# Hybrid encoder block: pooled channels read from PSUM, and low parts, divisions, weight splits and square sums in another order

**Profile.** How to read it: one execution, slowest core, us unless ns; L and a number is a source line. 1 busy time by engine, 2 the same in 40 slices (tenths; PEclk the granted TensorE clock), 3 DMA queues, 4 the chain that set the end, 5 groups by cost and what they waited for, 6 DMA issues and landing times.

```text
span 454.8 us, 7482 instructions; the slowest of 8 cores (449.3 to 454.8 us)
## 1 busy us (share of the span) xinstructions
PE 420.3 (92%) x2930; PEld 381.1 (84%) x2930; DVE 306.3 (67%) x444; ACT 258.9 (57%) x440; POOL 175.0 (38%) x134
## 2 busy tenths in 40 slices
PE   8897699697999999898699799999999999999994
PEld 7697698596776767665499799999999999999994
DVE  3787465468876698899999775555555655655542
ACT  3776778462987777699256554444444444444441
POOL 0047977832458677958243222112112112112101
PEclk9999699889999999999699899999999999999995
DMA  7999998200930000001145456665565556553002
GB/s 183 308 306 320 337 320 214 86 2 0 256 140 0 1 1 1 0 0 48 9 177 171 156 150 187 188 190 189 187 193 186 186 187 187 187 188 100 1 2 92
DMA packets 20647, 64.09 MB, mean 141 GB/s; under 512 B 2788, under 2 KB 3812, under 8 KB 19716
## 3 DMA queue, kind: packets, MB, share of 16 engines
q1 hardware_dynamic: 20612, 63.61, 44.9%
HBM read 62.55 MB, written 1.05 MB: 140 GB/s over the span
## 4 chain that ended last, share of the span: by engine, by line
PE 63%; DVE 13%; DMA 12%; ACT 3%; issue 3%; SPq 3%; POOL 2%; ACTq 0%; DVEq 0%; POOLq 0%
PE ps L71 15%; PE ps L73 15%; PE ps L72 15%; DMA ws_raw<-in_x_rest 10%; DVE p_lo L872 3%; PE ps L993 3%; PE ps L1047 2%; PE ps L1036 2%; PE ps L1037 2%; PE ps L1048 2%; PE ps L1049 2%; DMA ws_raw<-in_w_qu 2%; DVE rden L1360 2%; DVE o_sb L1364 1%; DVE rounded L1370 1%
## 5 line engine op out<-in xcount | busy, mean ns | idle before, releaser
L970 POOL TENSOR_TENSOR silu<-silu,rs 128x256 f32<-128x256 f32 x22 | 31.2, 1419 | 151.1 <-ACT silu L1301 151.1
L66 ACT ACTIVATE rounded<-ws_raw 128x1024 fp32r<-128x1024 f32 (+1 forms) x37 | 37.2, 1010 | 40.7 <-PE ps L73 26.5
L872 POOL TENSOR_TENSOR p_lo<-probs,p_hi 128x512 fp32r<-128x512 f32 (+1 forms) x31 | 43.4, 1407 | 26.2 <-ACT p_hi L66 25.4
L1195 ACT ACTIVATE probs<-ps 128x512 f32<-128x512 f32 (+1 forms) x68 | 40.6, 597 | 17.1 <-PE ps L1037 16.3
L575 POOL TENSOR_TENSOR x_lo<-ws_raw,rounded 128x1024 fp32r<-128x1024 f32 x14 | 33.9, 2450 | 35.9 <-ACT rounded L66 35.9
L66 ACT ACTIVATE p_hi<-probs 128x512 fp32r<-128x512 f32 (+1 forms) x68 | 42.3, 627 | 0.0
L872 DVE TENSOR_TENSOR p_lo<-probs,p_hi 128x512 fp32r<-128x512 f32 (+1 forms) x37 | 36.0, 982 | 7.5 <-ACT p_hi L66 7.4
L1047 PE MATMUL ps<-p_hi,v_hi 128*128 128x512 f32 (+1 forms) x68 | 28.9, 425 | 7.3 <-DVE p_lo L872 6.2
L1326 DVE TENSOR_REDUCE mx<-ps 128x1 f32<-128x1024 f32 x24 | 29.0, 1217 | 7.5 <-PE ps L993 7.3
L66 ACT ACTIVATE k_st<-ws_raw 128x1024 fp32r<-128x1024 f32 x19 | 20.1, 1057 | 24.6 <-PE ps L73 24.6
L71 PE MATMUL ps<-wkv_hi,rounded 128*128 128x256 f32 x112 | 32.9, 294 | 0.1
(11 more groups left out here) (273 smaller groups left out, 1533.9 us busy)
## 6 DMA issues: line engine op xcount, KB each, us to landing
ws_raw<-in_w_stream SPq DMA_DIRECT2D x74, 512.0 KB, 4.7
x_tok<-in_x_tok SPq DMA_DIRECT2D x16, 512.0 KB, 13.5
ws_raw<-in_x_rest SPq DMA_DIRECT2D x7, 1024.0 KB, 16.6
ws_raw<-in_w_qu SPq DMA_DIRECT2D x16, 256.0 KB, 8.5
x_own<-in_x_own SPq DMA_DIRECT2D x4, 288.0 KB, 7.9
q_raw<-in_w_kv SPq DMA_DIRECT2D x2, 512.0 KB, 11.2
rope<-in_rope SPq DMA_DIRECT2D x1, 896.0 KB, 10.8
out_x<-y_out SPq DMA_DIRECT2D x3, 256.0 KB, 2.0
```

The source lines that it names most:

```text
L66: return act.activation(hi, src, ACT.Copy, scale=scale)
L872: subtract(p_lo[0:r, n % RING, :], probs[0:r, n % P_RING, :], p_hi[0:r, n % RING, :].bitcast(F32), ALU.subtract).then_inc(pool_lo_done if ...
L970: pool.tensor_tensor(silu[:, f % 2, :], silu[:, f % 2, :], rs2[:], ALU.mult).then_inc(scaled_done, 1)
L1195: act.activation(probs[0:r, n % P_RING, :], ps[0:r, 4 + (g + kt) % 2, :], ACT.Exp, scale=SCALE).then_inc(exp_done, 1)
```

**Timings so far.**

| What | us |
|---|---|
| Median of 3 runs | 454.69 (453.53 to 454.82) |
| Profiled execution, its own time | 456.61 |
| Its span, slowest core | 454.8 (cores 449.3 to 454.8) |
| Busy: TensorE, VectorE, ScalarE, GpSimd | 420.3, 306.3, 258.9, 175.0 |
| p_lo on GpSimd, mean of one, 31 of them | 1.41 |
| p_lo on VectorE, mean of one, 37 of them | 0.98 |
| Exponential on ScalarE (128x512 from PSUM), mean of one | 0.60 |
| End of the last high part of the stream on ScalarE, timeline | 213.3 |
| Weight low part on VectorE (128x1024), mean of one | 1.22 |

**Reference program.**

```python
# x: 2048 tokens + 16 meta tokens, D_MODEL = 1024; 8 query heads, 2 key heads of 64; D_FF = 2816
h = rmsnorm(h_res, norm_mix[l])
proj = h @ w_in[l]                      # q (512), k (128), v (128), u (512)
...
attn = rmsnorm(gqa_bidirectional(q, k, v), attn_out_norm[l])
pool = rmsnorm(multiscale_pool(u, w_pool[l]), pool_scale[l])   # y = (window mean - u) @ w_pool, 4 groups of 128
mixed = jnp.concatenate([attn, pool], axis=-1)
h_res = h_res + mixed @ w_out[l]
h = rmsnorm(h_res, norm_ffn[l])
gu = h @ w_ffn_in[l]
h_res = h_res + (jax.nn.silu(gu[..., :D_FF]) * gu[..., D_FF:]) @ w_ffn_down[l]
...
return rmsnorm(h_res, norm_final)[:, N_META:]
```

**Patch.** The pooled channels stay in PSUM: y_sb and its copy are gone, ScalarE's high part and VectorE's low part read PSUM, and the squares are made by ScalarE from PSUM (two of 128x512), with their sums on GpSimd at key tiles 11 and 12. The division of the previous step's output (normalise) moves from key tiles 13 and 15 to 6 and 8. GpSimd has five p_lo tiles in the last step (0, 5, 7, 9, 11) where it had eight. Behind the output projection VectorE makes all h_lo before the weight low parts of tiles 9 to 11; the sums of squares of x2 get a buffer for each pair, GpSimd starts them when all h_lo are done, and TensorE's sum over partitions moves from ahead of the first up product to its middle.

```diff
...
-    OUT_AT, LAST_OUT_AT = (14, 16), (13, 15)
+    OUT_AT, LAST_OUT_AT = (14, 16), (6, 8)
     POOL_FROM = 4
...
     WINDOWS_AT = ((0, 14), (1, 4), (1, 10), (2, 4), (2, 10), (2, 14))
-    POOL_AT = (0, 2, 5, 7, 9, 11, 13, 15)
+    POOL_AT, LAST_POOL_AT = (0, 2, 5, 7, 9, 11, 13, 15), (0, 5, 7, 9, 11)
     FIRST_AT = 10
-    MAP_AT, Y_COPY_AT, Y_HI_AT, Y_SQ_AT = 1, 2, (5, 7, 9, 11), (4, 7, 10)
+    MAP_AT, Y_HI_AT, Y_SQ_AT, Y_SUM_AT = 1, (3, 4, 7, 8), (5, 9), (11, 12)
     STEPS = CT * KV
...
             q_lo = sb("q_lo", [HD + 1, KV, W], F32R)
-            y_sb = sb("y_sb", [P, GROUPS, OWN])
             window_sums = [sb(f"window_sums{j}", [P, UW]) for j in range(2)]
...
             h_lo = sb("h_lo", [P, KT, OWN], F32R)
-            sq_x2 = sb("sq_x2", [P, 2, 2 * OWN])
+            sq_x2 = sb("sq_x2", [P, OUT_PAIRS, 2 * OWN])
             o_scaled = sb("o_scaled", [P, GROUPS, OWN])
...
         const_in, windows, pooled = sem("a_const_in"), sem("a_windows"), sem("a_pooled")
-        y_done, y_copied, y_hi_done, y_lo_done = sem("a_y_done"), sem("a_y_copied"), sem("a_y_hi_done"), sem("a_y_lo_done")
-        sq_y_done, y_summed = sem("a_sq_y_done"), sem("a_y_summed")
+        y_done, y_hi_done, y_lo_done = sem("a_y_done"), sem("a_y_hi_done"), sem("a_y_lo_done")
+        sq_y_done, sq_y_added, y_summed = sem("a_sq_y_done"), sem("a_sq_y_added"), sem("a_y_summed")
         k_copied, ones_set = sem("a_k_copied"), sem("a_ones_set")
...
         def on_pool(n):
-            return n % 2 == 0 and n >= POOL_FROM if n < NKT else n % NKT in POOL_AT
+            if n < NKT:
+                return n % 2 == 0 and n >= POOL_FROM
+            return n % NKT in (POOL_AT if n < NKT * (STEPS - 1) else LAST_POOL_AT)
...
             return slice(2 * b, 2 * b + 2)
+        def y_of(k):
+            return ps[:, k // 2, k % 2 * OWN:(k % 2 + 1) * OWN]
...
                         parts[WINDOWS_AT.index((s, kt))]()
-                    if s == STEPS - 1 and kt in Y_SQ_AT:
-                        i = Y_SQ_AT.index(kt)
+                    if s == STEPS - 1 and kt in Y_SUM_AT:
+                        i = Y_SUM_AT.index(kt)
                         if i == 0:
-                            pool.wait_ge(y_copied, 1)
-                            pool.tensor_tensor(sq_y[:], y_sb[:], y_sb[:], ALU.mult).then_inc(sq_y_done, 1)
+                            pool.wait_ge(sq_y_done, 2)
                         else:
-                            pool.wait_ge(sq_y_done, i)
-                            n = GROUPS >> i
-                            pool.tensor_tensor(sq_y[:, 0:n], sq_y[:, 0:n], sq_y[:, n:2 * n], ALU.add).then_inc(sq_y_done, 1)
+                            pool.wait_ge(sq_y_added, 1)
+                        n = GROUPS >> (i + 1)
+                        pool.tensor_tensor(sq_y[:, 0:n], sq_y[:, 0:n], sq_y[:, n:2 * n], ALU.add).then_inc(sq_y_added, 1)
...
                 pool.tensor_tensor(x2[:, pair(b), :], x2[:, pair(b), :], m.x_own[:, pair(b), 0:OWN], ALU.add).then_inc(base_done, 1)
-            pool.wait_ge(sq2_done, 2)
+            pool.wait_ge(h_lo_done, KT)
             pool.tensor_tensor(sum_x2[:], sq_x2[:, 0, :], sq_x2[:, 1, :], ALU.add).then_inc(sum2_done, 1)
...
             pool.wait_ge(sum2_done, 1)
-            pool.tensor_tensor(sum_x2[:], sum_x2[:], sq_x2[:, 0, :], ALU.add).then_inc(sum2_done, 1)
+            pool.tensor_tensor(sum_x2[:], sum_x2[:], sq_x2[:, 2, :], ALU.add).then_inc(sum2_done, 1)
             pool.wait_ge(rs2_done, 1)
...
                 for g in range(GROUPS):
-                    last = matmul3(pe, ps[:, g // 2, (g % 2) * OWN:(g % 2 + 1) * OWN], m.wp_hi[:, g, :], m.wp_lo[:, g, :],
+                    last = matmul3(pe, y_of(g), m.wp_hi[:, g, :], m.wp_lo[:, g, :],
                                    m.d_hi[:, g, :], m.d_lo[:, g, :], True, True)
...
             def pooling_sums():
-                pe.wait_ge(sq_y_done, len(Y_SQ_AT))
+                pe.wait_ge(sq_y_added, 2)
                 pe.matmul(ps[:, MIX_SUMS, POOLING * OWN:(POOLING + 1) * OWN], ones[:], sq_y[:, 0, :], start=True,
...
                 for j in range(2):
-                    end = pe.matmul(ps[:, X2_SUMS, 0:OWN], ones[:], sq_x2[:, last % 2, j * OWN:(j + 1) * OWN], start=False, stop=j == 1)
+                    end = pe.matmul(ps[:, X2_SUMS, 0:OWN], ones[:], sq_x2[:, last, j * OWN:(j + 1) * OWN], start=False, stop=j == 1)
                 end.then_inc(ss2_done, 1)
...
                         pe.wait_ge(gu_done, f - 1)
-                    if half == 1 and f == 0:
-                        x2_sums()
                     if half == 1 and f == UP_X2:
...
                             pe.wait_ge(h_lo_done, k + 1)
+                        if f == 0 and half == 1 and k == KT // 2:
+                            x2_sums()
                         c = slice(k * P, (k + 1) * P)
...
             def y_high(k):
-                act.wait_ge(y_copied, 1)
+                act.wait_ge(y_done, 1)
                 act.wait_ge(m.gains_in, 16 * 3)
-                split_hi(act, m.y_hi[:, k, :], y_sb[:, k, :], g_mix[:, GROUPS + k:GROUPS + k + 1]).then_inc(y_hi_done, 1)
+                split_hi(act, m.y_hi[:, k, :], y_of(k), g_mix[:, GROUPS + k:GROUPS + k + 1]).then_inc(y_hi_done, 1)
+            def y_square(b):
+                act.activation(sq_y[:, pair(b), :].rearrange("p k n -> p (k n)"), ps[:, b, :], ACT.Square).then_inc(sq_y_done, 1)
...
                         y_high(Y_HI_AT.index(kt))
+                    if s == STEPS - 1 and kt in Y_SQ_AT:
+                        y_square(Y_SQ_AT.index(kt))
                     if s == STEPS - 1 and kt == FIRST_AT:
...
             def square_x2(b):
-                if b >= 2:
-                    act.wait_ge(sum2_done, 1)
-                act.activation(sq_x2[:, b % 2, :], flat(x2, b), ACT.Square).then_inc(sq2_done, 1)
+                act.activation(sq_x2[:, b, :], flat(x2, b), ACT.Square).then_inc(sq2_done, 1)
...
                 dve.wait_ge(y_hi_done, k + 1)
-                dve.scalar_tensor_tensor(m.y_lo[:, k, :], y_sb[:, k, :], g_mix[:, GROUPS + k:GROUPS + k + 1],
+                dve.wait_ge(sq_y_done, k // 2 + 1)
+                dve.scalar_tensor_tensor(m.y_lo[:, k, :], y_of(k), g_mix[:, GROUPS + k:GROUPS + k + 1],
                                          m.y_hi[:, k, :].bitcast(F32), ALU.mult, ALU.subtract).then_inc(y_lo_done, 1)
...
                         normalise(s - 1, out_at.index(kt))
-                    if s == STEPS - 1 and kt == Y_COPY_AT:
-                        dve.wait_ge(y_done, 1)
-                        dve.tensor_copy(y_sb[:], ps[:, 0:2, :].rearrange("p b (g n) -> p (b g) n", n=OWN)).then_inc(y_copied, 1)
-                    if s == STEPS - 1 and kt - 1 in Y_HI_AT:
-                        y_low(Y_HI_AT.index(kt - 1))
+                    if s == STEPS - 1 and kt - 1 in Y_SQ_AT:
+                        b = Y_SQ_AT.index(kt - 1)
+                        y_low(2 * b)
+                        y_low(2 * b + 1)
                     if s == STEPS - 1 and kt - 1 == FIRST_AT:
...
                     x2_low(2 * b - 1)
-                if b < OUT_PAIRS - 1:
-                    split_w(2 * OUT_PAIRS + b)
+                if b == 0:
+                    split_w(2 * OUT_PAIRS)
             x2_low(KT - 2)
             x2_low(KT - 1)
-            split_w(3 * OUT_PAIRS - 1)
+            for w in range(2 * OUT_PAIRS + 1, 3 * OUT_PAIRS):
+                split_w(w)
             dve.wait_ge(sd2_done, 1)
...
```

**Estimate beforehand.** VectorE, stretched by GpSimd, was taken to set the end of the last attention step. From 454.7 us, 3.3 us came off there and 0.9 us at the seam, giving 450.5 us, range 447.8 to 453.2.

**Effect.** The kernel now needs 1.2% less time.

The changed kernel takes 449.39 us (median of 4 runs, 448.81 to 450.5), the kernel before 454.12 us (453.53 to 454.82, 4 runs). The ratio is 0.988, with a 95% interval of 0.985 to 0.992: about 5 us less.

A forecast was written before the change was run, and what follows sets the result against it.

The forecast's parts named there:

- The mechanism of the sum: Last attention step: VectorE, busy 197.19 to 222.85 us and stretched by GpSimd, sets the end, not TensorE.
- less work on VectorE and GpSimd: Last attention step: copy gone 1.2 us, GpSimd relief 4.2, three added low parts minus 2.1; net 3.3 us off.
- the seam: Between attention and the feed-forward part: h_lo earlier and the moved sum over x2 save 0.9 us in all.
- The divisions: Last attention step: moving the division to tiles 6 and 8 shifts work and removes none.
- TensorE's long gap: Last attention step: TensorE's 4.46 us wait for one low part becomes shorter pieces as tiles 12 to 16 follow closely.
- The term for GpSimd's load: Last attention step: 6.5 us taken from GpSimd, at 0.65 us per microsecond, is worth 4.2 us to VectorE.
- h_lo coming earlier: At the seam: TensorE waits 1.93 us for h_lo; VectorE may make these first, counted as 0.8 us earlier.
- The wait for the split: Behind the seam: the up tile then waits 1.2 us for its own late split.
- The way to the other side: Early divisions hold up low part 8, ScalarE's ring and TensorE; late weight splits stall gate and up: 456.5 us; slower 0.06.

**Why the prediction was right in its total and wrong in its cause.**

**The total held, in part by luck.** 450.5 us was forecast and 449.39 us measured: 4.2 us less was forecast, and 4.7 us (medians) or 5.3 us (ratio 0.988) came. The mechanism of the sum, that VectorE ends the last attention step and that it is stretched by GpSimd beside it, was right: before, VectorE made the step's last low part until 220.6 us of core 1, and TensorE waited 5.8 us for its low parts. The terms were not. 3.3 us were counted for less work on VectorE and GpSimd and 0.9 us for the seam (the work between the output projection and the gate and up products); on top of the early divisions the runs give 1.2 to 1.3 us and nothing for these. The divisions were put at nothing and the clock was not named; they gave 3.1 us or more and 1.1 us. The errors mostly cancel.

**The main cause was written off.** The prediction said that moving the division of the previous step's output from key tiles 13 and 15 to 6 and 8 shifts work and removes none; it saw that TensorE's long gap would become shorter pieces, and gave that no price. This step failed, and the earlier divisions are the change's main cause. With that move alone, made to the kernel before, the ratio is 0.984 (0.977 to 0.990), and the last step falls from 27.34 to 24.2 or 22.6 us; with that move alone taken out of the changed kernel, the step is 27.65 us and the ratio 0.997 (0.992 to 1.002). The traces show three ways in which it works.

First, which piece runs beside GpSimd matters: a reciprocal takes 1.75 us with or without GpSimd beside it, while a low part of y read from SBUF takes 1.51 us beside it and 0.47 us otherwise. In the kernel before, divided early, VectorE needs 26.4 us instead of 31.0 for the step, and 3.8 of these 4.6 us are the low parts of y. Second, the divisions no longer stand between the last low parts, for which TensorE waits: its longest wait falls from 4.5 to 2.0 us. Third, in the changed kernel VectorE has pauses, and early divisions fill them: with late ones VectorE idles 6.5 us in the step and needs 30.8 us for it, with early ones 2.7 and 24.2 us (core 6 of both). Of these 6.6 us the pauses are 3.8, and 2.1 are the products with the reciprocal (o_sb), which met GpSimd's weight split when they came late.

The Trainium skill, "SBUF — State Buffer", section "SBUF: two separate sides", has VectorE and GpSimd take turns at one pair of ports, for a whole instruction, when VectorE's has two SBUF inputs and GpSimd's reads SBUF. The trace agrees: the slowed pieces are the low parts of the exponentials (p_lo, 0.69 to 1.79 us), o_sb (0.58 to 2.24 us for two) and y's low part from SBUF (0.47 to 1.51 us). The reciprocal, with one input, and the low part that reads y in PSUM are not slowed (1.75 and 0.44 us).

**The term for GpSimd's load was too large.** It priced a microsecond taken from GpSimd at 0.65 us of VectorE, 4.2 us for the square and three low parts, against 2.1 us for doing three more on VectorE. By that rate three parts moved alone give 0.7 us less; the kernel with only these moved had a step of 27.12 us, 0.2 us less, and a ratio of 1.002. The rate was read from one slowed low part and used for all of GpSimd's work, but only VectorE's pieces with two SBUF inputs pay, and only if they happen to meet. The reading itself was off as well: the low part at 204.97 us of core 5 (1.79 us) ran beside GpSimd's first sum of squares, and not beside the two low parts of 3.44 us:

```profile
204.73 1.48 POOL L952 TENSOR_TENSOR sq_y<-sq_y 128x512 f32<-128x512 f32 x1
```

All that the changed kernel has in the last step beyond the early divisions (copy gone, y from PSUM, squares on ScalarE, five parts on GpSimd) is worth 1.2 to 1.3 us: 24.2 to 22.9 us, or 22.6 to 21.4 us on the cores whose clock stays up. Without the early divisions it is worth nothing: 27.65 us against 27.34. The low part of y from PSUM is worth 3.6 us alone (27.34 to 23.8 us, medians), but only 0.4 us on top of the early divisions (24.2 to 23.8 us), as both take away the same slow pieces: the four low parts of y, 6.05 us before, take 2.3 us with early divisions and 1.9 us with both. The median span of a core says the same: 3.1 us less with the PSUM read alone, 5.3 us with the early divisions alone, 5.4 us with both. What the smaller edits give one by one was not tried.

**The clock was left out.** The sum had no term for it. Before, TensorE idled from 213 to 217 us of core 1 and then ran at 1.2 GHz to 222 us. With the shorter waits it does not fall so far, and the stage behind the step, where nothing was edited, went from 8.98 to 7.92 us: 1.1 us. With only y's low part read from PSUM, TensorE still waited 4.2 us for low parts, and that stage took 9.1 to 10.3 us. Nor did the prediction name the longest wait that is left, 1.8 us for GpSimd's sum of the squares of y.

**The seam gave nothing.** 0.9 us was forecast, 0.8 of it from h_lo coming earlier. ScalarE's weight splits held the last h_hi back, as forecast, and TensorE's wait for h_lo fell from 2.3 to 1.2 us, but counted from the norm of the attention half the gate products went on only 0.3 us earlier (20.35 against 20.66 us, core 1). Then the up product waited 0.5 us for its late weight split, and 1.8 us for GpSimd's sums of squares, which start only when all h_lo are done; with 3.5 us of waits instead of 2.3, from the attention norm to the end it took 221.7 us instead of 221.6. The wait for the split had been named, at 1.2 us, but taken off nowhere in the sum; the 1.8 us had not been named. Putting the seam back gave 220.9 to 222.1 us.

**The way to the other side** (divisions that hold up mid-stream low parts, 456.5 us) did not come. In the changed kernel TensorE waited 0.4 us for a score buffer there; with the divisions alone moved, 1.3 us for a low part.

**What to carry to other kernels.**

On an engine that has no pause, order can still change the sum of its work: if its pieces slow down beside another engine, let the ones that do not (here a reciprocal, or a piece that reads PSUM) run while the other engine is busy. On one that has pauses, put there what nobody waits for. Keep long pieces that nobody waits for out of the tail between pieces that are awaited. Two edits that save 3.1 and 5.3 us alone may save 5.4 us together, so price them together as well as apart.

**What was not expected of the hardware.**

After the same wait of 1.84 to 1.88 us at the same place of the changed kernel, the granted clock fell on four cores (core 1: 0.68 in 213 to 217 us) and stayed at 1.00 on the other four (core 0); the last step has two durations for this, 22.9 and 21.4 us. GpSimd is slowed as well: its 128x1024 weight low part took 4.83 us beside two of VectorE's (changed kernel, core 1), and 2.34 us where VectorE was at a reciprocal and at o_sb (kernel before, core 5):

```profile
213.56 4.83 POOL L962 TENSOR_TENSOR w_over_u<-ws_raw,v_lo 128x1024 fp32r<-128x1024 f32 x1 [2.08 <-ACT v_lo L66]
```

```profile
216.24 2.34 POOL L958 TENSOR_TENSOR w_over_u<-ws_raw,v_lo 128x1024 fp32r<-128x1024 f32 x1 [1.47 <-ACT v_lo L66]
```
